# One-hot rows of an expert-retrieval layer built token by token, in a layer kernel on eight cores

### What is the reference?

```python
idx = i1 * 128 + i2                       # expert of each selection
g = softmax(top_s, axis=-1)
u = expert_u[it]
act = gelu(einsum('td,tkd->tk', xt, u))
out = einsum('tk,tkd->td', gt * act, expert_v[it])
```

### What does the change do?

The one-hot rows of a token become 128 contiguous elements: the tiles are [128, 16 tokens, 128] where they were [128, 4, 128, 4] with the token innermost. Each row is written by a tensor-scalar operation that compares a table 0 to 127 with the index, a scalar in each partition; for rig a second scalar, the gate, multiplies in the same operation. Three tensor-tensor operations of 2048 elements become 32 operations of 128. The indices and gates (sl, slg) are now float32, and ScalarE fills them by two copies for each tile of 128 tokens instead of one. TensorE waits for four tokens at a time instead of sixteen.

```diff
-            ohj = HI.take_n("ohj", [128, 4, 128, 4], BF16, 2)
-            rig = HI.take_n("rig", [128, 4, 128, 4], BF16, 2)
-            sl = HI.take("sl", [128, 3, 512], BF16)
-            iota4 = HI.take("iota4", [128, 128, 4], BF16)
+            ohj = HI.take_n("ohj", [128, 16, 128], BF16, 2)
+            rig = HI.take_n("rig", [128, 16, 128], BF16, 2)
+            sl = HI.take("sl", [128, 2, 512], F32)
+            iota128 = HI.take("iota128", [128, 128], BF16)
...
-                            pe.wait_ge(S["oh"], 3 * k + 3)
                             for j in (0, 1) if half == 0 else (2, 3):
                                 p = ring(("E", k, j))
+                                pe.wait_ge(S["oh"], 4 * k + j + 1)
                                 for t in range(4):
-                                    m = pe.matmul(p[:, t * 128:(t + 1) * 128], lhsT=ohj[k % 2][:, j, :, t], rhs=rig[k % 2][:, j, :, t],
+                                    m = pe.matmul(p[:, t * 128:(t + 1) * 128], lhsT=ohj[k % 2][:, 4 * j + t, :], rhs=rig[k % 2][:, 4 * j + t, :],
                                                   start=True, stop=True)
...
-                            act.activation(out=sl[:, :, c0:c0 + 128], in_=bank(used["tn", T])[:, 0:384].rearrange("p (a b) -> p a b", a=3),
-                                           func=AF.Copy).then_inc(S["slc"], 1)
+                            act.activation(out=sl[:, :, c0:c0 + 128], in_=bank(used["tn", T])[:, 0:256].rearrange("p (a b) -> p a b", a=2), func=AF.Copy)
+                            act.activation(out=slg[:, c0:c0 + 128], in_=bank(used["tn", T])[:, 256:384], func=AF.Copy).then_inc(S["slc"], 1)
...
-                        iv = iota4[:].unsqueeze(1).to_broadcast([128, 4, 128, 4])
-
-                        def col(w):
-                            return sl[:, w, 16 * k:16 * k + 16].rearrange("p (q t) -> p q t", q=4).unsqueeze(2).to_broadcast([128, 4, 128, 4])
-
...
-                        dve.tensor_tensor(out=rig[i][:], in0=iv, in1=col(0), op=ALU.is_equal).then_inc(S["oh"], 1)
-                        dve.tensor_tensor(out=ohj[i][:], in0=iv, in1=col(1), op=ALU.is_equal).then_inc(S["oh"], 1)
-                        dve.wait_ge(S["oh"], 3 * K + 1)
-                        dve.tensor_tensor(out=rig[i][:], in0=rig[i][:], in1=col(2), op=ALU.mult).then_inc(S["oh"], 1)
+                        for t in range(16):
+                            q = 16 * k + t
+                            dve.tensor_scalar(out=rig[i][:, t, :], in0=iota128[:], scalar1=sl[:, 0, q:q + 1], scalar2=slg[:, q:q + 1],
+                                              op0=ALU.is_equal, op1=ALU.mult)
+                            m = dve.tensor_scalar(out=ohj[i][:, t, :], in0=iota128[:], scalar1=sl[:, 1, q:q + 1], scalar2=None, op0=ALU.is_equal)
+                            if t % 4 == 3:
+                                m.then_inc(S["oh"], 1)
```

More of the change, by code:

```diff
@@ L92, in build @@
     ident_d = dt_in("ident", [128, 128])
-    iota4_d = dt_in("iota4", [128, 512])
+    iota128_d = dt_in("iota128", [128, 128])
     iota16_d = dt_in("iota16", [128, 256])
@@ L1195, in stage_cdef @@
             junk = LO.take("junk", [128, D], BF16)
-            FB = Arena(nc, base, [(72, 127)])
+            FB = Arena(nc, base, [(72, 124.5)])
             wsl = FB.take_n("wsl", [128, 8, 8, 64], BF16, 2)
@@ L1207, in stage_cdef @@
             Wst = HI.take_n("Wst", [128, 128, 64], BF16, 2)
-            ohj = HI.take_n("ohj", [128, 4, 128, 4], BF16, 2)
-            rig = HI.take_n("rig", [128, 4, 128, 4], BF16, 2)
-            sl = HI.take("sl", [128, 3, 512], BF16)
-            iota4 = HI.take("iota4", [128, 128, 4], BF16)
+            ohj = HI.take_n("ohj", [128, 16, 128], BF16, 2)
+            rig = HI.take_n("rig", [128, 16, 128], BF16, 2)
+            sl = HI.take("sl", [128, 2, 512], F32)
+            iota128 = HI.take("iota128", [128, 128], BF16)
             iota16 = HI.take("iota16", [128, 16, 16], BF16)
+            slg = Arena(nc, base, [(124.5, 127)]).take("slg", [128, 512], F32)
             NX = 5
-            CT = Arena(nc, base, [(72, 127)])
+            CT = Arena(nc, base, [(72, 124.5)])
             xt = CT.take_n("cxt", [128, D], F32, NX)
@@ L1420, in pool_f @@
                     pool.dma_start(out=iota16[:], in_=iota16_d.rearrange("p (a b) -> p a b", a=16)).then_inc(S["io_in"], 16)
-                    pool.dma_start(out=iota4[:], in_=iota4_d.rearrange("p (a b) -> p a b", a=128)).then_inc(S["io_in"], 16)
+                    pool.dma_start(out=iota128[:], in_=iota128_d[:, :]).then_inc(S["io_in"], 16)
                     for s in range(NS):
@@ L1615, in step @@
                             if turn_at(s) == 0 and G >= 1:
-                                act.wait_ge(S["oh"], 96 * G)
+                                act.wait_ge(S["oh"], 128 * G)
                             c0 = turn_at(s) * 128
-                            act.activation(out=sl[:, :, c0:c0 + 128], in_=bank(used["tn", T])[:, 0:384].rearrange("p (a b) -> p a b", a=3),
-                                           func=AF.Copy).then_inc(S["slc"], 1)
+                            act.activation(out=sl[:, :, c0:c0 + 128], in_=bank(used["tn", T])[:, 0:256].rearrange("p (a b) -> p a b", a=2), func=AF.Copy)
+                            act.activation(out=slg[:, c0:c0 + 128], in_=bank(used["tn", T])[:, 256:384], func=AF.Copy).then_inc(S["slc"], 1)
                         if s - 1 in e_step:
@@ L2065, in prep_shared @@
         "ident": np.eye(128, dtype=f),
-        "iota4": g(np.broadcast_to(np.repeat(iota, 4)[None, :], (128, 512))),
+        "iota128": g(np.broadcast_to(iota[None, :], (128, 128))),
         "iota16": g(np.broadcast_to(np.repeat(iota[0:16], 16)[None, :], (128, 256))),
```

### What does the profiler show before the change?

The page is one execution under the profiler, slowest core; times in us unless marked ns, Lnnn a source line. Parts: engine busy times, 40 slices in busy tenths (PEclk is TensorE's granted clock), DMA queues, the critical chain, the costliest instruction groups (busy, mean ns, idle before and its releaser), DMA issues.

```text
span 3495.2 us, 52577 instructions; the slowest of 8 cores (3478.4 to 3495.2 us)
## 1 busy us (share of the span) xinstructions
PE 2997.4 (86%) x15304; PEld 1497.5 (43%) x15560; DVE 2245.6 (64%) x6253; ACT 1358.3 (39%) x2294; POOL 129.1 (4%) x252
## 2 busy tenths in 40 slices
PE   5775987886765464899999999999999999999999
PEld 2232433443432242344465444466444456544444
DVE  3776555664489983577886477888377788433333
ACT  4663664553633352222344322244322244321112
POOL 0000000001000000000000000000000000000000
PEclk9887996887988666999999999999999999999999
DMA  7571635598376759688665745556664556666553
GB/s 122 85 115 21 81 44 110 123 144 141 94 140 120 136 157 220 193 220 213 185 223 211 236 150 175 175 193 223 228 191 155 169 193 221 224 226 201 195 187 127
DMA packets 172101, 573.63 MB, mean 164 GB/s; under 512 B 11824, under 2 KB 77744, under 8 KB 163504
## 3 DMA queue, kind: packets, MB, share of 16 engines
q1 hardware_dynamic: 150176, 378.15, 33.4%
q0 software_dynamic: 21648, 192.10, 27.5%
HBM read 579.84 MB, written 162.53 MB: 212 GB/s over the span
## 4 chain that ended last, share of the span: by engine, by line
PE 66%; DVE 16%; issue 8%; DMA 5%; ACT 4%; DVEq 1%; SPq 0%; ACTq 0%; POOL 0%; POOLq 0%
PE ps_pO L157 23%; PE ps_pA L157 22%; PE ps_pX L1489 6%; PE ps_ppr L157 3%; PE ps_pX L157 2%; PE ps_bpX L157 2%; DMA sb_wsl<-wd_d 2%; PE ps_opr L157 2%; DVE sb_eq L1843 1%; DVE sb_eq L1840 1%; DVE sb_eq L1836 1%; PE ps_bpT L944 1%; PE ps_mpr L157 1%; PE ps_cpS L157 1%; PE ps_cpO L157 1%
## 5 line engine op out<-in xcount | busy, mean ns | idle before, releaser
L157 PE MATMUL ps_pA<-sb_hf,sb_ut 128*128 128x512 bf16 x4096 | 974.8, 381 | 12.6 <-ACT sb_ge L1639 10.1
L157 PE MATMUL ps_pO<-sb_vt,sb_gw 128*128 128x512 bf16 x3922 | 950.7, 381 | 39.1 <-DVE sb_gw L1925 15.7
L1639 ACT ACTIVATE sb_ge<-ps_pA 128x512 bf16<-128x512 f32 x512 | 305.5, 597 | 1248.4 <-PE ps_pA L157 1139.4
L157 PEld LDWEIGHTS ps_pO<-sb_vt,sb_gw 128*128 128x128 bf16 x4096 | 403.8, 99 | 495.0 <-issue 42.0
L157 PEld LDWEIGHTS ps_pA<-sb_hf,sb_ut 128*128 128x128 bf16 x4096 | 405.6, 99 | 479.9 <-issue 23.8
L1908 DVE TENSOR_TENSOR sb_acc<-ps_pO,sb_acc 128x512 f32<-128x512 f32 x512 | 354.0, 691 | 332.4 <-PE ps_pO L157 308.4
L1925 DVE TENSOR_TENSOR sb_gw<-sb_ge,sb_wsl 128x512 bf16<-128x512 bf16 x512 | 216.4, 423 | 404.6 <-ACT sb_ge L1639 313.3
L1630 ACT ACTIVATE sb_Wst<-ps_pX 128x512 bf16<-128x512 f32 x512 | 277.8, 596 | 208.9 <-PE ps_pX L1489 208.7
L1489 PE MATMUL ps_pX<-sb_rig,sb_ohj 128*128 128x128 bf16 x2048 | 283.3, 295 | 46.6 <-ACT sb_Wst L1630 24.1
L1489 PEld LDWEIGHTS ps_pX<-sb_rig,sb_ohj 128*128 128x128 bf16 x2048 | 226.3, 117 | 110.1 <-issue 61.1
L1872 DVE TENSOR_TENSOR sb_rig<-sb_iota,sb_sl 128x2048 bf16<-128x2048 bf16 x128 | 156.5, 1223 | 14.3 <-PE ps_pX L1489 14.3
(11 more groups left out here) (262 smaller groups left out, 3290.1 us busy)
## 6 DMA issues: line engine op xcount, KB each, us to landing
sb_ut<-ub SPq DMA_DIRECT2D x256, 512.0 KB, 4.5
sb_vt<-vb SPq DMA_DIRECT2D x64, 2048.0 KB, 9.7
wd_d<-sb_Wst POOLq DMA_DIRECT2D x32, 2048.0 KB, 8.3
sb_wsl<-wd_d SPq DMA_DIRECT2D x64, 1024.0 KB, 8.5
ub<-uT POOLq DMA_DIRECT2D x64, 512.0 KB, 9.0
vb<-ev POOLq DMA_DIRECT2D x64, 512.0 KB, 9.3
sb_xTp<-xTp POOLq DMA_DIRECT2D x6, 2048.0 KB, 17.8
sb_bxt<-xown SPq DMA_DIRECT2D x16, 512.0 KB, 6.3
```

The costliest lines, as they stand in the source:

```text
L157: m = pe.matmul(out_ap, lhsT=l, rhs=r, start=(i == 0), stop=(i == n - 1))
L1639: act.activation(out=ge[n % 2][:], in_=pA[n % 3][:], func=AF.Gelu_apprx_tanh).then_inc(S["ge"], 1)
```

### How fast was the old version?

| | |
|---|---|
| time, median of 3 runs | 3498.92 us |
| profiled execution, its time | 3496.8 us |
| its span, slowest core | 3495.2 us |
| PE busy | 2997.4 us (86%), 15304 instructions |
| DVE busy | 2245.6 us (64%), 6253 instructions |
| ACT busy | 1358.3 us (39%), 2294 instructions |
| one-hot products, L1489, x2048 | 283.3 us busy, 295 ns mean |
| each of the one-hot operations L1872, L1873, L1875, x128 | 156 us busy, 1220 ns mean |
| dense sum L1908 and product L1925 on DVE, x512 | 691 ns and 423 ns mean |

### What did the forecast say?

The prediction took TensorE to bound the one-hot slots before the change and the vector engine after it. +82 us in 96 slots and +45 us in group 0 sum to +127 us, giving 3625 us, range 3575 to 3690.

### Did it help?

The kernel now needs 6.4% more time.

The changed kernel takes 3712.6 us (median of 4 runs, 3708.3 to 3762.5), against 3498.9 us. It is slower, with a ratio to the kernel before of 1.064 (95% interval 1.053 to 1.075), about 214 us.

The account below looks back on a forecast made before the run.

Parts of the forecast that it names:

- TensorE set the pace, and that contiguous operands would save 60 ns for each product: One-hot slots of groups 1 to 3: TensorE sets 5.35 us; contiguous operands save 16 x 60 ns, so it needs 4.4 us.
- the vector engine would take over as the limit and hide this saving: One-hot slots of groups 1 to 3: the vector engine needs 6.2 us, above today's 5.35 us, hiding TensorE's saving.
- every one of the 32 operations would come 164 ns apart: Vector engine's one-hot operations: 128 elements with a scalar from a tile come 164 ns apart, 5.25 us a token group.
- this danger, up to 100 us: One-hot operations with two scalars from tiles might cost more than those with one, adding up to 100 us.
- 96 slots would each grow by 0.85 us: Dense one-hot slots, 32 in each of groups 1 to 3: each grows by 0.85 us, +82 us in all.
- the first group would end 45 us later: Group 0, beside cross-attention: 59 us more vector-engine work with little idle time, of which 45 us reach the end.
- the sum of 127 us: Whole kernel: +82 us from the 96 dense slots and 45 us from group 0 make +127 us.
- letting TensorE start after four tokens instead of sixteen hides nothing: One-hot slots: the smaller steps of the release hide none of the loss, since the vector engine is the limit.

### Why was the prediction right in direction and wrong in size?

**The main cause.** The change made 3 large DVE operations into 32 small ones, each of which reads one or two scalars from a tile, and every such read costs about 60 ns. With all the scalars as constants, the same operations in the same number, the kernel took 3394 us; with the scalars it takes 3713 us. DVE (the vector engine) became the limit of the one-hot slots, which are the dense slots in which 16 tokens' one-hot rows are also built: 7.10 us where TensorE had set 5.35 us. Why a read costs this, no run shows.

**That TensorE set the pace, and that contiguous operands would save 60 ns for each product: right.** With TensorE's reads alone made contiguous in the kernel before, the products came 56 in place of 116 ns apart, the slot went from 5.35 to 4.34 us (forecast 4.4), and the kernel took 98 us less.

**That the vector engine would take over as the limit and hide this saving: right.** In the three one-hot stretches of the dense part of the changed kernel DVE is busy for 675.4 of 676 us, and in the one beside cross-attention for 212.2 of 216 us; TensorE stands idle 243 us in all for one-hot rows.

**That every one of the 32 operations would come 164 ns apart: this step failed.** The forecast took this from the cross-attention's operation with one scalar from a tile, and it holds for the ohj operation (163 ns) but not for rig, which reads an index and a gate: 223 ns. 16 x 0.06 us make a token group 6.2 us in place of 5.25, and the slot 7.1 in place of 6.2. With the gate made a constant, the slot was 6.13 us and the kernel 3589 us. So the second scalar was worth 123 us. The prediction did name this danger, up to 100 us, but left it out of the sum, and 3625 + 100 us lies above the 3690 us at which its range ended. No row of the kernel before has an operation with two scalars from tiles, but the prediction's own figures held the step: 103 ns with constants and 164 ns with one scalar differ by 61 ns, and a second step of that size gives 225 ns. Over 2048 operations that is 125 us of work; the 96 token groups in the slots alone make about 94 us of it, which is what the prediction's 100 us covers.

**That 96 slots would each grow by 0.85 us, and the first group would end 45 us later: both too large.** The kernel with the gate constant is the case that this sum described. In it the dense part grew by 58 us (2181.6 against 2123.6 us) where 82 us were forecast, and group 0, the first group of tokens, whose one-hot rows are built beside cross-attention, ended 34 us later where 45 us were forecast. For the slots, 7 of the 24 us lie in the size (6.13 - 5.35 = 0.78 us). The other 17 us come from multiplying by all 96: each of the three groups has one slot without a token group amid its one-hot slots, and more behind them, where DVE has 0.95 us of work for 3.45 us of TensorE's and makes up about 6 us. Why group 0 took 34 and not 45 us was not traced; the 45 us were themselves a guess at how much of 59 us of work would reach the end. So the sum of 127 us would have been 93 us, and the error in the main step was partly hidden: with 0.96 us more for each token group, 96 in the slots and 32 in group 0, the same sum would have given about 3740 to 3750 us, above the measured 3713. In the changed kernel the two terms are +148 and +64 us; 96 x (7.10 - 5.35) would give 168 for the first.

**That letting TensorE start after four tokens instead of sixteen hides nothing: nearly right.** With one wait for 16 tokens the changed kernel took 3735 us, so the earlier start saves about 22 us, but it does not touch the limit: the vector engine's 7.1 us stay.

### What carries over to other kernels?

Before a large operation is split into many small ones, price the small form by an operation of exactly the same kind in the trace, counting the scalars that it reads from tiles, and by how far apart such operations start, not by their duration. If the trace has no such form, read the step from two forms that differ by one scalar, here 60 ns, and put one more such step times the count into the sum, or at least into the range. The number of operations by itself need not cost: 32 small ones with constants took no longer here than three large ones. And a layout can be good for one engine and its production bad for another: the two halves of a change are best tried apart, since here the contiguous operands alone were worth -98 us and the way in which they were made cost over 300 (3712.6 - 3398.3 us).

### What did the runs show of the hardware?

**Each scalar that these DVE operations read from a tile costs about 60 ns.** An operation of 128 bf16 elements starts 103 ns after the one before with constants, 163 ns with one float32 scalar from a tile, and 223 ns with two; one or two arithmetic steps made no difference. Scalars of other types were not tried. The Trainium skill, page "Vector Engine (DVE) Microarchitecture Reference", section "Measured stream behaviour on trn2", gives about 75 ns for an instruction after queue overlap, on top of its elements. With the 33 ns that 128 elements are worth here (from 190 ns at 128 and 419 ns at 1024 elements in the trace of before) that is an estimate of 108 ns. The trace comes near it for constants alone, with 103 ns.

**TensorE's reads with a stride of four bf16 elements are slow.** 128x128 products, weights and moving operand both strided, came 116 ns apart and contiguous 56 ns; the weight load lasted 117 against 98 ns, the matmul 297 against 219 ns. The Trainium skill, page "SBUF — State Buffer", section "Door 1: The DMA port swizzle", says that two accesses to a 16-byte line are enough for full bandwidth, which would make a stride of 8 bytes free. The trace differs for these products, and the measurement decides. How the cost is divided between the two operands was not tried.

**In the changed kernel's one-hot slots the granted clock fell after TensorE's waits of over 3 us, and not with its waits of up to 1.2 us.** Over the one-hot stretches of the dense part it was 1.00 before and 0.95 after the change. Where the changed kernel's TensorE waits up to 1.16 us, three times in a slot, it stayed at 1.00 (3070 to 3090 us). In group 2 TensorE waits four times for over 3 us, and each time the eight dense matmuls behind the wait took 3.41 to 3.57 us in place of 1.89:

```profile
3061.41 3.57 PE L157 MATMUL ps_pO<-sb_vt,sb_gw 128*128 128x512 bf16 x8 [3.14 <-DVE sb_gw L1925]
```

The granted clock behind this one was 0.50 (3064 to 3067 us), which is 1.2 in place of 2.4 GHz. With one wait for 16 tokens, some of the waits of 2.6 us were followed by slower matmuls too (3.17 us for eight, at a granted clock of 0.57), and others of the same length were not. In the changed kernel this cost nothing that the trace shows, since DVE was not idle in those stretches.
